# Hybrid decoder block: twelve weight casts handed over at once at the end of the prefix pass, instead of one by one between GpSimd's steps

**Trace summary.** How to read it: one execution, slowest core, us unless ns; L and a number is a source line. 1 busy time by engine, 2 the same in 40 slices (tenths; PEclk the granted TensorE clock), 3 DMA queues, 4 the chain that set the end, 5 groups by cost and what they waited for, 6 DMA issues and landing times.

```text
span 2867.8 us, 41801 instructions; the slowest of 8 cores (2850.5 to 2867.8 us)
## 1 busy us (share of the span) xinstructions
PE 2531.9 (88%) x14822; PEld 1392.8 (49%) x14822; DVE 1340.8 (47%) x2371; ACT 1112.8 (39%) x2291; POOL 316.7 (11%) x459
## 2 busy tenths in 40 slices
PE   1777874799998998998999999999999999899888
PEld 1433443555545545554554554554554554555554
DVE  1655440444535535446445455454453553543544
ACT  2655432415514524424523532531541541452322
POOL 2221111102001101100100200200200200110010
PEclk9988987899999999999999999999999999999999
DMA  9999979883564555555456456356356456555443
GB/s 176 149 152 170 152 182 143 207 287 137 191 215 167 184 198 191 177 199 204 162 199 213 156 197 235 139 195 232 133 192 228 148 191 211 177 178 203 164 161 146
DMA packets 117120, 526.12 MB, mean 183 GB/s; under 512 B 8895, under 2 KB 46702, under 8 KB 67513
## 3 DMA queue, kind: packets, MB, share of 16 engines
q1 hardware_dynamic: 72562, 474.43, 48.1%
q0 software_dynamic: 38576, 38.59, 12.5%
q10 hardware_dynamic: 5783, 10.42, 1.1%
HBM read 534.18 MB, written 55.05 MB: 205 GB/s over the span
## 4 chain that ended last, share of the span: by engine, by line
PE 64%; DMA 18%; ACT 6%; DVE 5%; POOL 3%; issue 3%; ACTq 1%; another core or an unknown queue 0%; DVEq 0%; SPq 0%; POOLq 0%
PE ps L164 62%; DMA wsc<-weights 12%; DMA win<-ct 5%; ACT junk L170 3%; PE ps L167 2%; ACT SC L170 2%; POOL XN L179 1%; ACT a_e L170 1%; DVE H L188 1%; DMA fgb<-final_norm_g 1%; DVE Z L182 1%; DVE HN L179 1%; DVE HN L188 1%; POOL sr_o L182 1%; ACTq L200 1%
## 5 line engine op out<-in xcount | busy, mean ns | idle before, releaser
L164 PE MATMUL ps<-YU,slot 128*128 128x384 bf16 (+3 forms) x3872 | 619.5, 321 | 0.0
L164 PEld LDWEIGHTS ps<-YU,slot 128*128 128x128 bf16 x3872 | 376.6, 97 | 242.2 <-issue 0.5
L164 PE MATMUL ps<-slot,U 128*128 128x512 bf16 (+1 forms) x2112 | 474.1, 384 | 0.8 <-ACT win L170 0.8
L164 PE MATMUL ps<-U,slot 128*128 128x384 bf16 (+1 forms) x2272 | 394.0, 334 | 42.5 <-DVE HN L188 37.6
L188 DVE SCALAR_TENSOR_TENSOR a_e<-ps,vec,a_e 128x384 f32<-128x384 f32 (+1 forms) x484 | 293.3, 606 | 268.8 <-ACT a_e L170 260.3
L164 PE MATMUL ps<-slot,shared 128*128 128x512 bf16 (+1 forms) x1552 | 342.2, 380 | 2.1 <-POOL shared L182 2.1
L164 PEld LDWEIGHTS ps<-slot,U 128*128 128x128 bf16 (+1 forms) x2112 | 207.7, 99 | 258.7 <-issue 22.9
L164 PEld LDWEIGHTS ps<-U,slot 128*128 128x128 bf16 x2272 | 227.2, 101 | 201.4 <-issue 69.5
L170 ACT ACTIVATE a_e<-ps,vec 128x384 f32<-128x384 f32 (+1 forms) x242 | 160.3, 662 | 342.0 <-PE ps L164 340.9
L170 ACT ACTIVATE junk<-H 128x1024 bf16<-128x1024 f32 x130 | 137.3, 1056 | 394.7 <-DVE H L182 272.5
L164 PEld LDWEIGHTS ps<-slot,shared 128*128 128x128 bf16 (+1 forms) x1552 | 151.0, 98 | 186.6 <-issue 8.7
(11 more groups left out here) (141 smaller groups left out, 2670.3 us busy)
## 6 DMA issues: line engine op xcount, KB each, us to landing
slot<-wsc SPq DMA_DIRECT2D x386, 1024.0 KB, 4.9
wsc<-weights POOLq DMA_DIRECT2D x35, 1024.0 KB, 37.1
slot<-wsc SPq DMA_DIRECT2D x22, 768.0 KB, 4.2
H<-xp SPq DMA_DIRECT2D x10, 1536.0 KB, 18.5
H<-xf SPq DMA_DIRECT2D x10, 1536.0 KB, 10.3
y<-H SPq DMA_DIRECT2D x10, 1536.0 KB, 12.0
win<-ct ACTq DMA_DIRECT2D x10, 240.0 KB, 17.3
win<-ct ACTq DMA_DIRECT2D x10, 196.0 KB
```

Source lines behind the costliest of these rows:

```text
L164: return Step(self, self.engine and self.engine.matmul(*a, **k))
```

**Timings so far.**

| | before |
|---|---|
| median of three runs | 2868.64 us |
| lowest run | 2864.85 us |
| the profiled execution | 2869.32 us |
| its span, slowest core | 2867.8 us |
| spans of its eight cores | 2850.5 to 2867.8 us |
| TensorE (PE) busy | 2531.9 us, 88% |
| VectorE (DVE), ScalarE (ACT), GpSimd (POOL) busy | 47%, 39%, 11% |
| casts, `wsc<-weights`, issue to landing, 1024 KB each | 37.1 us median |
| slot loads, `slot<-wsc`, issue to landing, 1024 KB each | 4.9 us median |

**Task.**

```python
u = rms_norm(h, norm_mix_g[l])
proj = u @ w_in[l]
q, k, v, r, a_lr, c_in, g_gla, g_conf = jnp.split(proj, pts, axis=-1)
log_a = jax.nn.log_sigmoid((a_lr @ w_alpha_up[l] + b_alpha[l])) / GATE_TAU
o = gla_chunked(qh, kh, vh, ah)[:, :, META_PAD:]            # gated linear attention
o = rms_norm(o.transpose(0, 2, 1, 3), gla_norm_g[l].reshape(GLA_HEADS, GLA_DVH))
o = o.reshape(B, L, GLA_DV) * jax.nn.silu(r)
br_gla = o @ w_gla_o[l]
c = c1 * jax.nn.sigmoid(c2)
c = causal_dwconv(c, conf_dw_w[l], conf_dw_b[l])            # 31 taps
c = layer_norm(c, conf_ln_g[l], conf_ln_b[l])
br_conf = jax.nn.silu(c) @ w_conf_o[l]
merged = jax.nn.sigmoid(g_gla) * br_gla + jax.nn.sigmoid(g_conf) * br_conf
h = h + merged @ w_out[l]
u = rms_norm(h, norm_ffn_g[l])
a, bv = jnp.split(u @ w_up[l], 2, axis=-1)
a = causal_dwconv(a, ffn_dw_w[l], ffn_dw_b[l])              # 3 taps
h = h + (jax.nn.silu(a) * bv) @ w_down[l]
h = rms_norm(h, final_norm_g)
```

**Modification.** After the last prefix tile all casts that are left (twelve) are handed over in one go, without the wait for the cast three before; in tile NP there are none between GpSimd's steps. The first 25 casts, and their waits, are as they were.

```diff
-        def pool_casts(pool, left, count):
+        def pool_casts(pool, left, count, brake=True):
 
             for _ in range(min(count, len(left))):
                 name = left.pop(0)
                 i = len(PIECES) - len(left) - 1
-                if i > 2:
+                if brake and i > 2:
                     pool.wait_ge(cast_sem[PID[first_uses()[i - 3]]], 16)
                 p = PID[name]
                 nk = piece_width(name) // 512
@@
                 pool_prefix_rows(pool, n)
                 if n:
                     pool_casts(pool, left, 2)
+            pool_casts(pool, left, len(left), brake=False)
             for n in range(NP, NT):
                 if n > NP:
                     pool_final(pool, n - 1)
-                pool_casts(pool, left, 1)
                 pool_window(pool, n, 0)
-                pool_casts(pool, left, 1)
                 pool_window(pool, n, 1)
-                pool_casts(pool, left, 1)
                 pool_heads(pool, n, 0)
-                pool_casts(pool, left, 1)
                 pool_heads(pool, n, 1)
-                pool_casts(pool, left, 1)
                 pool_window(pool, n, 2)
-                pool_casts(pool, left, 1)
                 pool_heads(pool, n, 2)
-                pool_casts(pool, left, 1)
                 pool_window(pool, n, 3)
-                pool_casts(pool, left, 2)
                 if n + 1 < NT:
...
                 TT = tokens(n)
-                pool_casts(pool, left, len(left))
```

**Effect.** Run time went down by 0.83%.

The changed kernel ran at 0.9917 of the kernel before (95% interval 0.9895 to 0.9939): about 24 us faster, where 42 us were forecast. Its profiled execution took 2844.12 us, with a span of 2842.6 us on its slowest core (core 0), against 2869.32 and 2867.8 us before. In some executions of every kernel here the cores of one die ran at a lower clock and took longer (over 3000 us in this comparison); those are not compared.

What follows compares the result with a forecast made beforehand. The prediction held that TensorE idles in the first full tile because GpSimd is late, not for want of arithmetic. Stalls of 54 us removed, less 12 us lost to the casts' traffic, gave 42 us net: 2827 us, range 2807 to 2858.

Steps and rivals of the forecast that it cites:

- what comes back: First full tile: casts' traffic slows the up projection's weight loads and the window loads near 370 us; 12 us lost.
- The stalls go: First full tile: TensorE's waits behind GpSimd's late XN and merge disappear; 33.8 and 17.9 us, 54 us with small remainders.
- small remainders: First full tile: lesser TensorE waits counted within the 54 us; 1.9 us behind the merge, a few at the heads.
- 16.6 us of slack from 350 to 390 us: Transfers before the up projection: idle time in three 10 us stretches where casts can now run early; 16.6 us.
- No piece should be missing, the last cast lands near 520 us: End of the late casts: the last lands near 520 us and is wanted only after 540 us.
- The strongest way to slower: GpSimd's queue lacks room for some fifteen casts, delaying its first window step; 2920 us; slower by over 2%: 0.05.

**Why the prediction was right in its direction, and mis-sized what comes back.**

**Main cause.** The 24 us are the difference of two larger sums. TensorE's stalls behind a standing GpSimd go; with the twelve late casts left out altogether, so that their traffic goes too, that is worth 63.3 us (2797.5 against 2860.7 us on one chip). The casts' traffic on transfer engines that are now full gives about 37 us of it back (2834.9 us with the casts). The tile shows where the rest comes from: before, the transfers were idle for some 32 us of it (shares of 0.79, 0.75 and 0.47 from 340 to 400 us, 0.76 and 0.62 from 520 to 560 us), first because GpSimd held casts back, and behind 535.3 us, where the last cast had landed, because only weight loads were left; after, they are full from 320 to 540 us.

Each half of the change was run alone. With the casts handed over early but GpSimd still waiting at its old places, the kernel ran at 0.9938 of before: the casts landed sooner, and TensorE's wait for `XN`, the normalised rows, fell from 35.4 to 8.0 us although GpSimd still waited. With GpSimd never waiting but the casts handed over between its steps as before, it ran at 0.9969, although TensorE reached the up projection 77 us earlier: the casts' traffic then ended some 15 us later than with the whole change, and TensorE waited 37.2 us for weights. The whole change ran at 0.9917. That the idle time of the transfers sets the size of the gain is a reading that fits these runs; it was not tested by itself.

**The stalls go: right, and perhaps larger than counted.** The prediction counted 54 us of TensorE waits behind GpSimd: 33.8 us for `XN`, 17.9 us for VectorE's product `y` (the prediction's mtmp), whose buffers GpSimd's merge had to free, and small remainders. These waits are gone in the profile after. The 63.3 us of the kernel without late casts is the most they can be worth, as the casts' traffic is gone there too. An 8.3 us wait for the scaled heads `HN`, of which the prediction counted almost nothing, went as well. TensorE's granted clock was 0.50 to 0.66 of full speed in the stalls before; what that cost was not separated.

**What comes back: the step that failed.** The prediction gave 12 us for the window loads and the up projection's weights together. It measured 37.4 us: 2834.9 us with the change against 2797.5 us without the late casts, on one chip. It has two parts:

- The window loads near 375 us meet the casts. Their step in the chain of waits took 12.13 us before and 30.99 us after, and TensorE's own waits for them 9.8 and 20.4 us. With six of the twelve casts left out this price stayed, and that kernel stood 15.5 us above the one with none (2813.05 against 2797.5 us), its window waits about 12 us above in the mean of the eight cores (19.3 against 7.4 us).
- The up and the down projection share the transfers with the last casts: 22 us more (2834.9 against 2813.05 us). The up projection took 54.9 us instead of 38.5; slot loads, the loads of weight pieces into SBUF, landed after 17.0 us (median) in it instead of 6.2 us in that of before.

That there was no room could have been read from the profile before. Two rows give the work (the queues from 325 to 570 us: packets, MB, share of the 16 engines):

```profile
q0 software_dynamic: 13078, 13.17, 49.3%
q1 hardware_dynamic: 3959, 28.59, 36.3%
```

The casts took 0.493 x 245 = 120.8 us of all 16 engines for 13.17 MB, so a cast of 1.05 MB takes about 9.6 us of them; a weight load takes 0.363 x 245 / 28.59 x 1.05 = 3.3 us. By this estimate the eleven loads of the up projection need 36 of its 38.5 us. There is no room in it for a cast, and TensorE's lead (the up projection began at 490.0 us instead of 545.7; the prediction had 488 instead of 541) moved it right into them. The prediction noted the 0.86 share of that stage and 16.6 us of slack from 350 to 390 us, and then priced the collision by feel. Had it set the gain to the idle time that the transfers have to give, 32 us from 320 to 560 us, it would have been 8 us off instead of 18. That end is chosen with the result known: up to 600 us there are 5.6 us more of idle time, so the sum is a rough bound and not a forecast.

**"No piece should be missing, the last cast lands near 520 us": wrong, but harmless.** It was handed over at 325.4 us and landed after 240.5 us, at 565.9 us. In between, from 325 to 570 us, weight loads had 47.6% of the transfers, where they had 36.3% before while TensorE stood. The sync engine, which hands over the weight loads, waited 23.0 us for casts. Yet with the down pieces loaded from pieces cast long before, and all casts still running, the kernel took 2834.6 us against 2834.9: no gain. What a late cast costs in the changed kernel is its traffic: with the six down casts left out it took 2813.05 us.

**The strongest way to slower: did not come.** The prediction's worst case was a queue without room for fifteen casts, with GpSimd standing before its first step of the tile. GpSimd's queue took the thirteen casts in 11.09 us, with up to fifteen in flight, though the last few took 1.9 to 2.1 us each instead of 0.85. GpSimd was free at 328 us, 70 us before its next step.

The Trainium skill, page "DMA: Bandwidth & Descriptors", section "Issuing engines are not separate DMA queues", says that transfers from the scalar, sync and GpSimd engines end up on the same 16 engines and interleave. The trace agrees: in the up projection the weights' queue has 60.7% and the casts' 41.8%, which together is all there is. The same page, "Queues, rings and completion order", says that each engine takes turns between its queues; a deep queue of casts should then slow a weight load but not block it, and the loads did land in 14 to 20.5 us there, with the last three casts still in the other queue (3423 packets from 488 to 570 us, at 1042 for a cast).

**What stays open.** The change (0.9917) and the early hand-over with waits (0.9938) differ by about 8 us on one chip, but the intervals overlap and the two were measured at different times. The cores of the second kernel bear the difference out: with 2.6 us of TensorE's waits behind the merge the tile took 224.5 us, with 15.4 to 23.8 us 236.1 to 243.3 us, and in the changed kernel, without such a wait, 224.6 to 229.1 us. How much of the gain is due to the transfers' slack before 400 us and how much to that behind 520 us was not separated.

**What to carry to other kernels.**

When a wait in an engine's program order goes, ask first what the freed engine will compete for. If transfers are near full in that stretch, look at their idle time there, and not only at the stall that disappears: here 32 us were idle, 54 us of stalls went, and 24 us were gained. Add up work by queue (share times length) before and after, rather than time from issue to landing, which grows with the depth of the queue and says little on cost. Bulk transfers that no one awaits yet are best started where the transfers have idle time, and away from small urgent ones: here the window loads that met them cost 12 to 15 us.

**What was not expected of the hardware.**

- A cast from HBM to HBM of one piece takes about 9.6 us of all 16 transfer engines, three times the 3.3 us of a load of the same bfloat16 piece to SBUF (both estimates, from the queues' shares and MB from 325 to 570 us in the kernel before).
- GpSimd's queue accepted some fifteen casts (1024 KB each) in flight without standing; only the hand-over of the last ones grew from 0.85 to 2.11 us.
- Loads on another queue were slowed beside the casts, but not blocked: from 325 to 545 us, with up to fifteen casts in flight at first and a few at the end, a weight load took 14.7 us in the median and 20.5 us at most, where the same stretch had 9.8 and 18.0 us before. In the up projection alone it was 17.0 us, against 6.2 us before, where no cast was in flight.
